# A third bank pair for the up products of the first feed-forward tile, and five fronts' rows asked for inside the last mixer block

**Profile.** How to read it: one execution, slowest core, us unless ns; L and a number is a source line. 1 busy time by engine, 2 the same in 40 slices (tenths; PEclk the granted TensorE clock), 3 DMA queues, 4 the chain that set the end, 5 groups by cost and what they waited for, 6 DMA issues and landing times.

```text
span 2352.3 us, 41070 instructions; the slowest of 8 cores (2324.3 to 2352.3 us)
## 1 busy us (share of the span) xinstructions
PE 2210.5 (94%) x14069; PEld 1322.1 (56%) x14069; DVE 1348.4 (57%) x2219; ACT 963.4 (41%) x1673; POOL 950.0 (40%) x1641
## 2 busy tenths in 40 slices
PE   3987987999999999999999788999999999999998
PEld 1443543454544445454545356777777777777774
DVE  1754672555747464655647366666666666666662
ACT  3655532241423233242423345455455555554442
POOL 2443451433424343433424233344444444444443
PEclk8998998999999999999999899999999999999999
DMA  9999999789796769587454770011111111111112
GB/s 186 236 247 249 194 185 188 263 210 275 201 266 210 212 232 235 213 217 263 171 213 177 238 291 19 19 55 54 55 55 55 55 55 55 55 55 46 39 44 82
DMA packets 109847, 362.86 MB, mean 154 GB/s; under 512 B 9552, under 2 KB 43472, under 8 KB 87888
## 3 DMA queue, kind: packets, MB, share of 16 engines
q1 hardware_dynamic: 75408, 321.93, 41.4%
q0 software_dynamic: 34240, 38.31, 12.6%
HBM read 333.23 MB, written 95.16 MB: 182 GB/s over the span
## 4 chain that ended last, share of the span: by engine, by line
PE 79%; DMA 10%; DVE 3%; another core or an unknown queue 2%; issue 2%; POOL 2%; ACT 1%; SPq 1%; DVEq 0%; POOLq 0%; ACTq 0%
PE pb L651 25%; PE pb L693 24%; PE pb L644 13%; PE pb L711 13%; DMA sg<-x 2%; DMA xb<-x_scr 2%; DMA T<-w_in 2%; DMA uT<-x 2%; DMA wblk<-w_in 1%; DVE acc L1291 1%; PE pb L658 1%; PE pb L665 1%; DMA wbuf<-wblk 1%; DVE R L1095 1%
## 5 line engine op out<-in xcount | busy, mean ns | idle before, releaser
L1291 DVE SCALAR_TENSOR_TENSOR acc<-pb,cw,acc 128x512 f32<-128x512 f32 x704 | 526.2, 749 | 336.3 <-ACT acc L1042 297.8
L693 PE MATMUL pb<-HB,WUP 128*128 128x258 bf16 x5632 | 676.0, 273 | 26.0 <-DVE acc L1291 25.2
L693 PEld LDWEIGHTS pb<-HB,WUP 128*128 128x128 bf16 x5632 | 544.9, 97 | 173.5 <-issue 38.2
L651 PE MATMUL pb<-hT,wbuf 128*128 128x512 bf16 x2304 | 528.4, 379 | 0.0
L1485 POOL TENSOR_TENSOR actT<-acc 128x128 bf16<-128x128 f32 x704 | 298.9, 456 | 508.5 <-DVE acc L1291 492.0
L1042 ACT ACTIVATE acc<-pb,cb,cw 128x512 f32<-128x512 f32 x352 | 273.3, 776 | 438.8 <-PE pb L693 438.8
L711 PE MATMUL pb<-WDN,actT 128*128 128x512 bf16 x1408 | 354.3, 379 | 0.0
L651 PEld LDWEIGHTS pb<-hT,wbuf 128*128 128x128 bf16 x2304 | 219.0, 98 | 232.3 <-issue 0.2
L711 PEld LDWEIGHTS pb<-WDN,actT 128*128 128x128 bf16 x1408 | 136.5, 98 | 100.4
L1452 POOL TENSOR_TENSOR sg<-tmp 128x512 bf16<-128x512 f32 x64 | 80.9, 1264 | 246.2 <-DVE tmp L1259 246.2
L1095 DVE SCALAR_TENSOR_TENSOR R<-R,dc,pb 128x256 f32<-128x256 f32 x240 | 100.5, 475 | 95.3 <-PE pb L665 95.1
(11 more groups left out here) (144 smaller groups left out, 2496.2 us busy)
## 6 DMA issues: line engine op xcount, KB each, us to landing
wbuf<-wblk SPq DMA_DIRECT2D x131, 1024.0 KB, 7.5
xb<-x_scr SPq DMA_DIRECT2D x64, 512.0 KB, 4.1
out<-xb SPq DMA_DIRECT2D x32, 512.0 KB, 2.6
sg<-x SPq DMA_DIRECT2D x22, 512.0 KB, 12.9
wup_b<-w_up POOLq DMA_DIRECT2D x11, 1024.0 KB, 23.6
WUP<-wup_b SPq DMA_DIRECT2D x11, 1024.0 KB, 19.6
xr<-x SPq DMA_DIRECT2D x16, 512.0 KB, 9.5
yr<-x SPq DMA_DIRECT2D x16, 512.0 KB, 10.9
```

Of the source, the lines that this page charges most:

```text
L651: ins = e.matmul(bank(*key), lhsT=w[:, kb, (b % 4) * 128:(b % 4) * 128 + 128], rhs=rhs[:, kb, :], start=(kb == 0), stop=(kb == 7))
L693: ins = e.matmul(pairs[K % 2][:, t * 512:t * 512 + 258], lhsT=WUP[ch // 4][:, kb, (ch % 4) * 128:(ch % 4) * 128 + 128], rhs=HB[j % 2][:, k ...
L1291: stt(out=a[:], in0=u[:, :, tap:tap + 256], scalar=cw[:, ch, tap:tap + 1], in1=a[:], op0=ALU.mult, op1=ALU.add).then_inc(f_cv, 1)
```

**Starting point.**

- time, median of 3 runs: 2357.34 us (2354.21 to 2369.8)
- the profiled execution's own time: 2353.83 us
- its span (slowest core; others from 2324.3): 2352.3 us
- TensorE busy: 2210.5 us (94%)
- VectorE busy: 1348.4 us (57%)
- ScalarE busy: 963.4 us (41%)
- DMA, share of the chain that ended last: 10%

**Computes.**

```python
merged = jax.nn.sigmoid(a_ret) * y_ret + jax.nn.sigmoid(a_sgu) * y_sgu
x = x + _rmsnorm(merged @ w_out, g_post_mix)
h2 = _rmsnorm(x, g_pre_ffn)
...
hid = h2 @ w_up                    # 1024 -> 2 x 2816
hid = conv(hid, width 3) + conv_b  # each feature by itself
a, b = jnp.split(hid, 2, axis=-1)
y = x + _rmsnorm((jax.nn.gelu(a) * b) @ w_down, g_post_ffn)
```

**Modification.** In the first feed-forward tile the up products go round three bank pairs instead of two, and a step waits for the taps of the third step before it. The fronts of the first four quarters use banks 6 and 7 instead of 6 and 4, and the first down product waits for the taps of the step that last used its banks. The rows of the first five fronts are loaded inside the last mixer block, after its last retention output and ahead of the loads of its last two output weights (SO1, RO1); rows 3 and 4 go to buffers (gsv) of their own. The squares and factors of the first fronts move into that block as well. Up-weight groups 7 and 2 are asked for after the fifth front is normalized. One semaphore of the kernel's start is merged into another (not shown).

```diff
--- before.py
+++ after.py
-            d_gp = sem("d_gp")
+            d_gp, d_xg = sem("d_gp"), sem("d_xg")
...
-            for g in range(FRONT0):
+            for g in range(3):
                 use['f', g] = len(use)
...
             def xbuf(kind, n):
+                if kind == 'f' and n in (3, 4):
+                    return gsv[n - 3]
                 return xb[use[kind, n] % 3]
 
             def xready(kind, n):
+                if kind == 'f' and n in (3, 4):
+                    return d_xg, 32
                 return d_xb[use[kind, n] % 3], 16 * (use[kind, n] // 3 + 1)
...
             def hb_bank(P):
+                if P < 4:
+                    return banks[6 + P % 2]
                 return banks[4 + 2 * ((P + 1) % 2)]
+
+            def up_pair(K):
+                return pairs[K % 3 if K < STEPS else K % 2]
+
+            def up_free(K):
+                if K < STEPS:
+                    return K - 3
+                return K - 2
...
-                    for g in range(3):
-                        load_x1('f', g)
                     e.dma_start(out=cw[:], in_=cwl[:, :, :]).then_inc(d_c2, 16)
                     e.dma_start(out=cb[:], in_=cbl[:, :]).then_inc(d_c2, 16)
                     load_xr(NST - 1, 0)
@@ -556,11 +567,12 @@
                         load_up(g)
                     load_w(NST, 'WO0')
                     load_w(NST, 'WO1')
-                    for g in range(3, FRONT0):
-                        load_x1('f', g)
-                    for g in (1, 7, 2, 8, 3, 9):
+                    for g in (1, 8, 3, 9):
                         load_up(g)
                     load_x1('f', FRONT0)
+                    e.wait_ge(f_xn, FRONT0)
+                    for g in (7, 2):
+                        load_up(g)
                     load_xr(NST - 1, 2)
                     load_xr(NST - 1, 3)
 
...
                         load_w(j, 'RO0')
+                        if j == NST - 1:
+                            e.wait_ge(p_o, 8 * NST)
+                            e.wait_ge(v_z, 4 * NST)
+                            for g in range(3):
+                                load_x1('f', g)
+                            for g in (3, 4):
+                                e.wait_ge(d_x1st[g % 4], 16 * (g // 4 + 1))
+                                e.dma_start(out=gsv[g - 3][:], in_=x1_scr[g * 128:(g + 1) * 128, :]).then_inc(d_xg, 16)
                         load_w(j, 'SO1')
...
-                    if K >= 2:
-                        e.wait_ge(f_cv, 2 * (K - 2) + 2)
+                    if up_free(K) >= 0:
+                        e.wait_ge(f_cv, 2 * up_free(K) + 2)
                     else:
                         e.wait_ge(*last[2 * K])
                         e.wait_ge(*last[2 * K + 1])
...
-                            ins = e.matmul(pairs[K % 2][:, t * 512:t * 512 + 258], lhsT=WUP[ch // 4][:, kb, (ch % 4) * 128:(ch % 4) * 128 + 128],
+                            ins = e.matmul(up_pair(K)[:, t * 512:t * 512 + 258], lhsT=WUP[ch // 4][:, kb, (ch % 4) * 128:(ch % 4) * 128 + 128],
                                            rhs=HB[j % 2][:, kb, t * 256:t * 256 + 258], start=(kb == 0), stop=(kb == 7))
...
                         if d == 0:
+                            e.wait_ge(f_cv, 2 * (STEPS - 3) + 2)
                             e.wait_ge(d_dn[0], 16)
                             e.wait_ge(d_dn[1], 16)
...
+                        if j == NST - 1 and t == 21:
+                            square2(0)
+                            square2(1)
+                        if j == NST - 1 and t == 23:
+                            normed2(0)
+                            square2(2)
...
                     if j == NST - 1:
-                        square2(0)
-                        for g in range(1, FRONT0):
+                        for g in range(3, FRONT0):
+                            normed2(g - 2)
                             square2(g)
-                            normed2(g - 1)
+                        normed2(FRONT0 - 2)
                         normed2(FRONT0 - 1)
...
-                            act(out=acc[2 * (p % 2) + half][:], in_=pairs[K % 2][:].rearrange("p (t n) -> p t n", t=2)[:, :, 0:256],
+                            act(out=acc[2 * (p % 2) + half][:], in_=up_pair(K)[:].rearrange("p (t n) -> p t n", t=2)[:, :, 0:256],
...
-                            u = pairs[K % 2][:].rearrange("p (t n) -> p t n", t=2)
+                            u = up_pair(K)[:].rearrange("p (t n) -> p t n", t=2)
...
+                        if j == NST - 1 and t in (22, 23):
+                            front(t - 22)
...
-                        if j == NST - 1 and b < FRONT0:
-                            front(b)
+                        if j == NST - 1 and b + 2 < FRONT0:
+                            front(b + 2)
```

More of the change, by code:

```diff
@@ L117, in build_nc @@
         d_const = sem("d_const")
-        d_gcol = sem("d_gcol")
         d_dc = sem("d_dc")
@@ L449, in sync_prog @@
                 load_x(0)
-                e.dma_start(out=gcol[:], in_=gcols[:, :]).then_inc(d_gcol, 16)
+                e.dma_start(out=gcol[:], in_=gcols[:, :]).then_inc(d_const, 16)
                 e.dma_start(out=lgt, in_=logits[0:1, :].to_broadcast([128, 8])).then_inc(d_const, 16)
@@ L911, in scalar_prog @@
                         normed(q - 1)
-                e.wait_ge(d_const, 16 * 2)
+                e.wait_ge(d_const, 16 * 3)
                 act(out=lg[:], in_=lgt, func=AF.Exp, scale=-1.0).then_inc(s_aset, 1)
@@ L1096, in r_update @@
                                 op1=ALU.add).then_inc(v_R, 1)
-                e.wait_ge(d_gcol, 16)
+                e.wait_ge(d_const, 16 * 3)
                 ht(0)
```

**Outcome.** Faster: a run takes 1.1% less time than it did.

The change makes the kernel faster: 2331.06 us against 2356.45 us (medians of six executions each), a ratio of 0.9887 with a 95% interval of 0.9847 to 0.9928. That is 26.6 us of 2356, and by the interval 17 to 36 us. The prediction's 2331 us and its 28 us for the two parts lie inside. Ratios leave out executions in which a die ran disturbed (one of the six after, 2694.3 us), medians don't, so the ratio is the figure to compare.

What follows compares the result with a forecast made beforehand. TensorE was taken to set the end, with no idle time behind the first feed-forward tile. Savings of 13.9 us before the tile and 14 in it make 28, 2357 to 2329, put at 2331 for moved loads; range 2317 to 2346.

Steps and rivals of the forecast that it cites:

- the two parts: Waits for rows in the last mixer block (13.9 us) and waits in the first feed-forward tile (14 us), together 28 us saved.
- TensorE sets the end behind the first tile: Behind the first feed-forward tile TensorE has no idle time, so time it loses before that is lost for good.
- The approach: Last mixer block: asking for five fronts' rows before the up weights removes 11.9 us of waiting and about 2 us, together 13.9.
- The feared price: Five row loads delay last output and up weights; TensorE stands over 28 us, kernel takes 2365 us; chance of slower 0.03.
- 2 us for moved loads: Whole kernel: small losses from moved loads, for which the forecast was 2331 us instead of 2329.
- The short waits in the tile: First tile: 0.91 us ahead of each pair of steps; a third bank pair covers the chain, most of 24.8 us goes.
- The stall for the rows of front 6: First tile: TensorE runs to about 31 us, taps free a pair near 39; stall of 8 to 9 us, before 3.10.
- The tile's waiting after: First tile: TensorE's 24.8 us of waiting becomes about 11, the stall and 2 us elsewhere, so 14 are saved.
- The prediction's likeliest outcome: Whole kernel: faster by over 1%, chance 0.58, against 0.39 for within 1% and 0.03 for slower.

**Why the prediction was right.**

The main cause of the gain is the end of two separate idle times of TensorE, in a part of the kernel where it sets the end. In the approach to the first feed-forward tile it waited up to 11.9 us behind rows that were queued behind up weights and output weights; with the five row loads moved ahead of those weights (and the squares and the order of the up weights that go with them), but two bank pairs, the approach fell from between 54.7 and 59.8 us, by core, to 45.8 us on seven cores and 47.5 on one, and the kernel took 0.9960 of its time. In the tile two bank pairs didn't cover the chain behind a product; with the third pair alone the tile fell from about 110 us to 93.6 to 96.4 us, and the kernel took 0.9942. Both together measured 0.9887, or 26.6 us of 2356; the two alone sum to 23.1 us (9.4 and 13.7), which is the same within their intervals.

Point by point:

- "TensorE sets the end behind the first tile, so what it loses before is lost for good." Right: from the tile's end to the kernel's end each core takes 868.4 to 868.6 us before and 868.4 to 868.7 us after, and from 1480 us on TensorE waits 0.4 to 1.5 us in all (cores 0 and 6, before and after). The saving passes through whole.
- The approach, forecast as 13.9 us: 11.9 us of waiting and about 2 us for matmuls at the lower clock. On the core from which it was read the approach went from 59.8 to 45.8 us, 14.0 us. The feared price, that the five loads delay the last output and up weights, didn't come: 45.8 us holds on all eight cores, with no wait for a weight in it, and the way from the block before takes 130.0 to 130.1 us before and after. A small price shows in the tile instead: with the early rows and the new order of the up weights it was longer by 1.3 us with two bank pairs (mean of the eight cores in the profiled executions, 110.0 to 111.3 us) and by 1.9 us with three (94.7 to 96.6). The prediction had allowed 2 us for moved loads.
- The short waits in the tile, 0.91 us ahead of every two steps (3.69 us of matmuls). A step's product, ScalarE's tap and VectorE's two taps take longer than two bank pairs let TensorE run on; three pairs are enough, and seven steps then run in one piece in 12.48 us. The Trainium skill reads such a row the same way: its page "Perfetto Trace Analysis", section "Optimization Strategy", says that the same gap, repeated on the engine that should be saturated, can mean too few SBUF or PSUM buffers, and the trace agrees with its 0.91 us, gone with the third pair.
- The stall for the rows of front 6, forecast as 8 to 9 us where 3.10 us had stood. Its steps hold on the slowest core: ScalarE was free for the rows 26.4 us behind the tile's start (1417.72 less its wait of 13.06 and less the start, 1378.30; forecast 26), and TensorE ran dry at 31.2 us (1421.39 less 11.89 and less the start; forecast 31). Only the landing was later, 39.4 us instead of 35.6, and so the stall was 11.9 us there; over the eight cores it was 6.6 to 11.9 us, and 8.5 on the core from which the forecast was read. The 35.6 us count from 1373.77 us, where the view that was read cuts the first group of matmuls off; the tile began at 1373.33, so before the change the rows landed 36.1 us behind its start. After it they were asked for 12.6 us behind the start instead of 10.8, and took 26.8 us instead of 25.3. The place in the queue makes it: with the same request put ahead of the 5.8 MB of down weights the stall was gone, and the tile took 87.1 to 89.0 us instead of 94.6 to 100.3.
- The tile's waiting after, forecast as about 11 us: 9.7 to 15.4 us over the cores. On core 0 the tile went from 110.4 to 96.2 us, 14.2 us against 14 forecast.

So the sum was 28 us and the measurement 26.6 us, with an interval of 17 to 36 us. The two causes hardly touch each other: each part alone changed its own stretch, on the mean of the cores within about 2 us of what it changes there in the whole change. That the median meets the predicted 2331 us to the microsecond is luck: five of the six executions run from 2323.7 to 2348.8 us. The prediction's likeliest outcome, faster by over 1%, came out by the ratio (1.1%), but its interval, 0.7 to 1.5%, doesn't settle it.

The Trainium skill has a sentence beside the stall: its page "DMA: Bandwidth & Descriptors", section "Queues, rings and completion order", says that each DMA engine consumes the descriptors of a queue in ring order. The trace agrees: rows requested at 1390.91 us behind two requests for down weights landed 26.8 us later, and rows requested 0.58 us ahead of them, with nothing else moved, were there when ScalarE came for them.

**What to carry to other kernels.**

Where one engine sets the end and shows the same short wait ahead of every group, compare its run-ahead (buffers times step) with the chain that frees a buffer: here one more buffer took nearly all of the short waits, since VectorE's two taps (1.6 us) fit into a step (1.9 us). A faster stage also asks earlier for its next data, so look up what these wait behind in the queue; here most of what the third pair left over was one small load queued behind a large one that was needed much later. Where cores differ by more than the change is worth, measure it by stretches on each core, and check that the stretch behind it stays equal.

**What the runs showed of the hardware beyond that.**

The cores of one execution reach the last block's output products 20 us and more apart, before (1290.39 to 1314.57 us) as after (1288.76 to 1332.49 us). Before they form two groups: 1311.98 to 1314.57 us on four cores and 1290.39 to 1301.95 us on the four others. The late group sets the kernel's time, and it also had the longer waits in the approach (10.1 to 11.9 us against 5.7 to 6.5). The difference is there by the second of the eight blocks, whose output products begin at 505.6 to 529.8 us before and at 504.0 to 547.8 us after; from there on all cores keep step. What makes it ahead of that isn't shown.

A wait of TensorE cost more than its length: in the tile after, the mean clock was 0.93 of 2.4 GHz on core 6, with its 11.9 us of standing, and 16 matmuls took 3.60 us behind it. With front 6's rows ahead of the down weights the tile of the profiled core has the clock at 1.00, and the same 737 matmuls are busy for 80.84 us instead of 83.42 (first the tile after, then this one):

```profile
1378.30:1478.60 100.30, 83.42 (x737) 70.88 (x736) 70.84 (x99) 53.40 (x78) 38.84 (x92) 0.93 0.41 138
...
1375.50:1462.60 87.10, 80.84 (x737) 69.32 (x736) 70.67 (x99) 53.57 (x78) 38.75 (x92) 1.00 0.46 159
```
